# TensorE's experts written out one behind the other, without the loop over rounds of seven

**Profiler page.** One profiled execution on the slowest core, in us unless ns is written; L12 is line 12 of the kernel. 1 busy time (PEld: TensorE's weight loads), 2 busy tenths in 40 slices (PEclk: granted clock), 3 DMA queues, 4 the chain that ended last, 5 costly groups with the idle time before them and its releaser, 6 DMA issues.

```text
span 1237.7 us, 23997 instructions
## 1 busy us (share of the span) xinstructions
PE 1013.2 (82%) x9205; PEld 438.0 (35%) x9206; DVE 273.4 (22%) x691; ACT 255.2 (21%) x489; POOL 67.5 (5%) x96
## 2 busy tenths in 40 slices
PE   6999898989967797899966787787969779767764
PEld 3877654543311243334312231232324224211111
DVE  1587465251100011111100010010111111100002
ACT  2531254222211122122211121121212112111111
POOL 0122036310000000000000000000000000000000
PEclk9999999979977899899988796898979989976787
DMA  9998473779999946699999999999999999999994
GB/s 344 398 370 243 126 293 126 279 299 420 421 421 421 421 196 275 238 418 421 420 421 420 420 420 421 421 420 421 420 420 403 420 421 411 421 421 421 421 421 185
DMA packets 75935, 454.80 MB, mean 367 GB/s; under 512 B 8996, under 2 KB 11044, under 8 KB 26600
## 3 DMA queue, kind: packets, MB, share of 16 engines
q1 hardware_dynamic: 70680, 435.11, 86.4%
q0 software_dynamic: 5168, 18.48, 4.4%
HBM read 452.51 MB, written 1.05 MB: 366 GB/s over the span
## 4 chain that ended last, share of the span: by engine, by line
PE 32%; DMA 31%; SPq 23%; issue 6%; DVE 6%; ACT 2%; POOL 0%; DVEq 0%; ACTq 0%
SPq L303 19%; PE psum L842 14%; DMA warena<-in_w_down 7%; DMA work<-in_w_down 6%; DMA parena<-in_w_down 6%; PE psum L874 6%; DMA warena<-in_w_gu 4%; DMA work<-in_w_gu 2%; DMA work<-in_w_ada 2%; PE psum L671 2%; DMA h<-in_w_ada 2%; PE psum L785 2%; DMA warena<-in_w_qkv 1%; SPq L326 1%; PE psum L643 1%
## 5 line engine op out<-in xcount | busy, mean ns | idle before, releaser
L842 PE MATMUL psum<-warena,work 128*32 128x512 f32 x1776 | 263.5, 703 | 59.5 <-DMA warena<-in_w_gu 53.5
L1403 DVE TENSOR_SCALAR work<-psum 128x256 f32<-128x256 f32 x47 | 20.0, 425 | 674.6 <-PE psum L842 674.6
L842 PE MATMUL psum<-parena,work 128*32 128x512 f32 x984 | 140.4, 671 | 20.5 <-DMA parena<-in_w_gu 20.5
L842 PEld LDWEIGHTS psum<-warena,work 128*32 128x32 f32 x1776 | 54.7, 118 | 236.3 <-DMA warena<-in_w_gu 135.9
L1083 ACT ACTIVATE work<-work 128x256 f32<-128x256 f32 x47 | 19.6, 417 | 514.5 <-DVE work L1403 514.5
L874 PE MATMUL psum<-warena,work 128*32 128x256 f32 x1600 | 99.6, 381 | 18.5 <-DMA warena<-in_w_down 18.4
L874 PE MATMUL psum<-parena,work 128*32 128x256 f32 x1008 | 63.8, 385 | 9.6 <-DMA parena<-in_w_down 9.6
L842 PEld LDWEIGHTS psum<-parena,work 128*32 128x32 f32 x984 | 30.1, 115 | 114.9 <-DMA parena<-in_w_gu 65.6
L874 PEld LDWEIGHTS psum<-warena,work 128*32 128x32 f32 x1600 | 48.3, 110 | 56.5 <-DMA warena<-in_w_down 25.0
L799 PE MATMUL psum<-work 32*128 32x256 f32 x768 | 61.4, 438 | 0.6 <-ACT work L1092 0.6
L1083 ACT ACT_TABLE_LOAD x47 | 60.3, 1283 | 1.3 <-issue 0.5
(11 more groups left out here) (212 smaller groups left out, 1061.6 us busy)
## 6 DMA issues: line engine op xcount, KB each, us to landing
warena<-in_w_gu SPq DMA_DIRECT2D x144, 1024.0 KB, 26.5
parena<-in_w_gu SPq DMA_DIRECT2D x89, 1024.0 KB, 26.0
warena<-in_w_down SPq DMA_DIRECT2D x76, 1024.0 KB, 25.8
parena<-in_w_down SPq DMA_DIRECT2D x39, 1024.0 KB, 26.4
work<-in_w_gu SPq DMA_DIRECT2D x23, 1024.0 KB, 27.1
work<-in_w_down SPq DMA_DIRECT2D x13, 1024.0 KB, 26.6
warena<-in_w_ada SPq DMA_DIRECT2D x16, 512.0 KB, 11.9
warena<-in_w_qkv SPq DMA_DIRECT2D x4, 2048.0 KB, 32.1
```

Source lines behind the costliest of these rows:

```text
L842: mm = pe.matmul(gate_up[part_rows(q)], xgT[:, k % PC, k // PC, :], gate_and_up(unit[k], q), start=False, stop=(k == KC - 1))
L1403: dve.tensor_scalar(gate_sb, psum[:, GATE_UP, 0:PW], LIMIT, None, ALU.min).then_inc(swiglu, 1)
```

**Timings so far.**

| | before |
|---|---|
| median of three runs | 1241.52 us (1238.94 to 1241.67) |
| the profiled execution | 1239.41 us, span 1237.7 us, mean granted clock 0.896 |
| TensorE busy (matmuls) | 1013.2 us, 82% of the span, 9205 instructions |
| VectorE / ScalarE busy | 273.4 us (22%) / 255.2 us (21%) |
| read from HBM | 452.51 MB, 366 GB/s over the span |
| weight units (queue 1) | 86.4% of 16 DMA engines' span |
| instruction queues (8 and 14) | 1.21 MB, 87 packets |
| first and last bias matmul (line 837), which opens a block | 262.8 us and 1194.1 us |

**Reference program.**

```python
def clamped_swiglu_expert(xb, w_gu, b_gu, w_down, b_down):
    gu = xb @ w_gu + b_gu                    # w_gu: 1024 x 2048 for one expert
    gate = jnp.minimum(gu[..., :D_EXPERT], SWIGLU_LIMIT)
    up = jnp.clip(gu[..., D_EXPERT:], -SWIGLU_LIMIT, SWIGLU_LIMIT)
    glu = gate * jax.nn.sigmoid(gate * SWIGLU_ALPHA)
    return ((up + 1) * glu) @ w_down + b_down  # w_down: 1024 x 1024

top_val, top_idx = lax.top_k(logits, TOP_K)    # 4 of 32 experts
gates = jax.nn.softmax(top_val, axis=-1)
# each token goes through its 4 experts; the results are added, weighted by gates
```

**Change tried.** TensorE's loop over rounds is taken away, and Python writes the 32 experts out one after the other, each with its place in the ring and its number as constants. The code of an expert, its inner loop over blocks included, stays as it is, and so do the other four engines' programs.

```diff
-            with pe.Fori(0, E // CYCLE) as i:
-                for r in range(CYCLE):
-                    expert(pe.snap(CYCLE * i + r), UNITS * r % PLACES)
-            for e in range(E - E % CYCLE, E):
+            for e in range(E):
                 expert(e, UNITS * e % PLACES)
```

**Predicted.** The prediction took the stream of weights, about 421 GB/s, to bound the kernel from the start of the experts. From 1241.5 us it took 12 us for the first jump and 1 us for the third: 1228.5 us, range 1223 to 1237.

**Outcome.** Faster: a run takes 1.1% less time than it did.

The kernel after takes 1227.35 us (median of four runs, 1226.11 to 1228.99), against 1240.94 us for the kernel before (four runs with the one taken beside it). The ratio is 0.989, with a 95% interval of 0.9878 to 0.9903: 13.6 us less. The profiled execution took 1226.11 us with a span of 1224.4 us, 13.3 us shorter than the span of before.

The account below looks back on a forecast made before the run.

Parts of the forecast that it names:

- What bounds the kernel: From the experts' start: weight stream at about 421 GB/s; TensorE counts only where the stream lacks a free place.
- four blocks of the seventh expert: At the first jump: the seventh expert's four blocks have just ended when TensorE stands still.
- The size at the first jump: Behind the seventh expert: 12 to 13 us of lateness where the stream runs dry; 11 to 13 us won.
- The second jump: Jump at 700 us: falls while the stream is full, and wins nothing.
- The third jump: Last jump back: costs TensorE 6.80 us, windows after it lose little; 1 us counted as won.
- Straight code adds no wait: From expert to expert without a jump: issue gap 0.38 us, also in the first round; no wait added.
- The rival: Threefold code fetched anew: some 7 us stops, three where the stream is dry, about 1260 us; slower by over 0.3%: 0.05.
- The sum: Whole kernel: 1241.5 us less 12 (first jump) less 1 (third jump) gives 1228.5 us.

Follow-up runs that it names:

- the kernel with 58 transposes: 58 useless 128x128 transposes put ahead of the 8th expert in the kernel after, no jump; 1234.59 us, ratio 0.9953 to the kernel before.

**Why the prediction was right, and where a term of it was wrong.**

The main cause: the jump back at the end of the first round of seven experts made TensorE late at the only one of the three jumps where the stream of weights was out of free places, and the change takes that jump away. With that jump alone put back the kernel took 1240.79 us, as the kernel before did (1239.57 us beside it; ratio 1.0009, 0.9996 to 1.0023); with the jump behind the 21st expert alone put back it took 1226.65 us, as the kernel after did (1227.35 us). From the start of the seventh expert's last block to the matmuls on the last unit the profiled executions took 750.1 us before, 738.0 after, 750.0 with the first jump alone and 738.0 with the third alone.

**What bounds the kernel.** The prediction said that the stream of weights does (the loads of the experts' weights, each into a free place of a ring in SBUF), and that TensorE counts only where the stream stands still for want of a place. This held. 12.45 us of useless transposes at full clock, put into the straight code ahead of the eighth expert, took it to 1241.36 us; the same transposes ahead of the 15th left it at 1227.84 us. In the first case the DMA engines fell to 190 GB/s in the 20 us from 500 us on, in the second they stayed at 419 to 420 GB/s around the transposes.

**Why there.** An expert's units, the 12 loads of 1 MB that its weights come in, free their places in its last block only. The seventh expert has five blocks and frees nothing in the first four; its last block frees twelve places, which are filled while the eighth expert works on its first of two blocks, which again frees nothing. When the last of these loads had landed, there was nothing to load until the eighth expert's second block had begun. Everything that moved that block moved the loads: without the jump it began 12.6 us earlier, and the first load behind the pause was issued 12.6 us earlier too (502.84 us against 515.40). The prediction spoke of four blocks of the seventh expert; the trace of before has five, starting at 399.04, 428.45, 442.92, 457.39 and 471.87 us. Its sum does not use that number. The stream stands still for want of a place during the earlier of these blocks too, at 159 and 106 GB/s in the windows from 440 and 460 us before and at 156 and 104 after: some 27 us lost, about twice what the change won, which it leaves as they were.

**The size at the first jump.** The prediction put 6.75 us of standing, 2.35 us more within the first unit and slower matmuls at half clock (0.50 granted from 493.2 to 497.9 us) at 12 to 13 us of lateness together, and counted 11 to 13 us as won. Its 28 us for the block with the gap are 27.4 by its own rows, which makes 12.4 us. The lateness was 12.6 to 12.7 us, and the two 20 us windows behind it lost 1.1 us where they had lost 13.6: 12.5 us won. The start of the matmuls on the last unit moved by 12.1 us (1222.00 to 1209.95 us), so nearly nothing of it was given back on the way.

**The second jump.** The prediction gave the jump behind the 14th expert nothing, because the stream was full there. 112 useless transposes at its place bear that out: they made TensorE 11.4 us late, where the jump had made it 12.4 us late, and the kernel took 1227.84 us, as the kernel after did.

**The third jump: the term that was mis-sized.** The prediction counted 1 us for the jump behind the 21st expert, from small losses of the stream in the windows behind it. The term measured nothing: with this jump alone put back TensorE stood still for 7.44 us and was 10.0 us late, and the kernel was not slower (1226.65 us, and 738.0 us to the last unit, as without a jump). There the lateness was less than the 12.6 us of the kernel before; but the kernel with the first jump alone, which is without the second and the third, had gained nothing on the kernel before either (750.0 against 750.1 us to the last unit). The small losses were not the jump's: in the trace of before the windows from 920 to 960 us and from 1020 us stood at 413, 399 and 406 GB/s, 2.1 us lost in all; after the change the first two are full, and the window from 1000 us, with an expert of three blocks, stands at 373 GB/s, 2.3 us lost. In each of the eight kernels traced the stream lacks 2.0 to 2.6 us between 880 and 1060 us, with this jump or without it. What the stream did not lose in the one place it lost in the next.

**Straight code adds no wait.** The prediction said so from the first round, where the loop's code is new as well and the gap from expert to expert is no longer than later (the row that it gave, 0.38 us at 528.98 us, is of the second round; in the first the gaps are 0.38 to 0.87 us). This held: 0.26 us from expert to expert at 486.91 and 516.30 us, and all idle time that ends in `issue` ahead of the bias matmuls fell from 39.1 to 13.6 us, of which the three stops of 6.7 to 6.8 us are 20.3. The instruction queue moved 54 packets instead of 61 (56 with either the first or the third jump alone), and 1 instead of 4 between 480 and 520 us, where the first jump was: each jump had fetched code again. The page "Runtime: NRT & Kernel Launch" of the Trainium skill, section "Instruction fetch mechanics", says that a taken branch to code that is no longer at hand stalls until that code has been fetched, while straight code is fetched ahead. The trace agrees, with 6.7 to 7.4 us for a jump over seven experts, and with no gap of issue where the jump goes back over one block of one expert (501.38 us).

**The rival.** The prediction named one: code three times as long, fetched anew expert by expert, with stops of some 7 us in several places, would have given about 1260 us. It did not occur: no gap of `issue` between two experts of the straight code is above 0.9 us.

**The sum.** 12 us for the first jump and 1 us for the third were forecast, and 13.6 us were measured between the medians (ratio 0.989, 0.9878 to 0.9903). The first jump gave 12.1 us on the way to the last unit, and the third nothing; that the gain still came within 1 us of the 13 us forecast is in part luck. In the two profiled executions 1.2 us more come from the matmuls behind the last unit, which took 1.11 and 1.75 us against 1.98 and 2.13 us at a lower granted clock (0.80 against 0.50). They do not go with the loop: with the first jump back the first of these groups took 1.11 us as well, at a clock of 1.00, in a profiled execution of 1241.39 us. How much of the difference of the medians is due to that, and to differences ahead of the seventh expert's last block (it starts at 471.87 to 475.93 us in the eight traces), was not settled.

**What to carry to other kernels.**

Where weights stream through a ring of places, read from the windows when the stream stands still, and look at what TensorE does just before a place comes free: in this kernel time taken out there was won nearly one for one (12.1 us for 12.7), and about as much time at the two other places that were tried (10.0 and 11.4 us) was worth nothing. A jump back over much code is worth taking away where it lies in such a place; which jump that is depends on how many blocks the experts have, so with other inputs it may be another one, or none (only one set of inputs was run). A small loss of a stream that follows a stop may be the stream's own slack, and be lost again at the next heavy expert; only what is still won at the last load counts.

**What the runs showed of the hardware that was not expected.**

- The stop at the same kind of jump was not always of the same make: 6.75 and 2.35 us in two parts at the first jump of before (6.80 and 1.80 us at its third), 6.98 and 1.87 us with the first jump alone, and 7.44 us in one part with the jump behind the 21st expert alone. What makes the difference stays open.
- A float32 transpose of 128x128 by TensorE in a row of 112 took 111 ns each at full granted clock (12.45 us in all), where a pair of them is shown with 0.44 us (484.86 us in the kernel with 58 transposes). The estimate of 210 ns for one, with which the first of these kernels was sized, was nearly twice too long: a pair says little of the pace in a row.
